# Attention stage of a two-layer hybrid step: softmax ahead of the recurrence's output, direction matrices summed, array halves alternated

**Profile.** The page is one execution under the profiler, slowest core; times in us unless marked ns, Lnnn a source line. Parts: engine busy times, 40 slices in busy tenths (PEclk is TensorE's granted clock), DMA queues, the critical chain, the costliest instruction groups (busy, mean ns, idle before and its releaser), DMA issues.

```text
span 918.0 us, 12933 instructions
## 1 busy us (share of the span) xinstructions
PE 858.4 (94%) x5610; PEld 550.1 (60%) x5610; DVE 231.0 (25%) x471; ACT 160.9 (18%) x301; POOL 31.8 (3%) x55
## 2 busy tenths in 40 slices
PE   5699999899979999999997999999879999999997
PEld 4486767687655544555444788878655553555434
DVE  1234512510551000110002445392341001010003
ACT  3235211421331000000001211400221000000001
POOL 5000000011010000000000000000010000000000
PEclk9799999989999999999999999999999999999999
DMA  9995674842748999999999973544639999999991
GB/s 318 387 356 185 243 282 167 330 165 55 320 200 361 426 421 428 429 429 428 429 428 388 386 274 118 200 167 168 262 121 411 430 423 423 431 429 428 431 427 55
DMA packets 59969, 292.73 MB, mean 319 GB/s; under 512 B 2962, under 2 KB 5127, under 8 KB 47573
## 3 DMA queue, kind: packets, MB, share of 16 engines
q1 hardware_dynamic: 57908, 289.96, 79.0%
q10 hardware_dynamic: 1248, 1.08, 0.4%
q0 software_dynamic: 768, 1.04, 0.4%
HBM read 290.36 MB, written 1.70 MB: 318 GB/s over the span
## 4 chain that ended last, share of the span: by engine, by line
PE 73%; DMA 17%; DVE 5%; ACT 2%; issue 1%; SPq 0%; POOL 0%; DVEq 0%; POOLq 0%
PE ps L1624 20%; DMA ring<-in_moe_w_up 14%; PE ps L1647 8%; PE ps L1740 8%; PE ps L1301 6%; PE ps L1611 4%; PE ps L1664 4%; PE ps L1307 4%; PE ps L1259 4%; PE ps L1435 3%; PE ps L1516 3%; DMA ring<-in_mod_w 3%; PE ps L1238 1%; PE ps L1527 1%; DMA ring<-in_hy_conv_w 1%
## 5 line engine op out<-in xcount | busy, mean ns | idle before, releaser
L1624 PE MATMUL ps<-ring,arena 128*64 128x512 f32 x1024 | 224.0, 593 | 5.1 <-DMA ring<-in_moe_w_up 3.4
L1624 PEld LDWEIGHTS ps<-ring,arena 128*64 128x64 f32 x1024 | 77.0, 137 | 147.7 <-issue 145.7
L1647 PE MATMUL ps<-ring,arena 128*64 128x512 f32 x512 | 113.4, 595 | 1.1 <-ACT arena L723 1.1
L1740 PE MATMUL ps<-hT,ring 128*128 128x256 f32 x384 | 84.1, 380 | 0.3 <-ACT modT L579 0.3
L1740 PEld LDWEIGHTS ps<-hT,ring 128*128 128x128 f32 x384 | 72.6, 190 | 11.4 <-issue 1.2
L1647 PEld LDWEIGHTS ps<-ring,arena 128*64 128x64 f32 x512 | 36.2, 137 | 66.4 <-issue 63.2
L1105 DVE TENSOR_TENSOR arena<-ps,arena 128x256 f32<-128x256 f32 x32 | 18.2, 609 | 217.8 <-PE ps L1624 217.8
L1259 PE MATMUL ps<-ring,csil 128*32 128x128 f32 x1536 | 53.8, 299 | 15.5 <-DMA ring<-in_mod_w 5.7
L1611 PE MATMUL ps<-arena 128*128 (+1 forms) x512 | 63.2, 285 | 4.6 <-DVE arena L1087 4.6
L1611 PEld LDWEIGHTS ps<-arena 128*128 128x128 f32 x512 | 61.7, 201 | 4.8 <-DVE arena L1087 4.8
L1301 PE MATMUL ps<-hT,ring 128*128 128x256 f32 x256 | 59.8, 394 | 3.2 <-ACT hT L523 3.2
(11 more groups left out here) (261 smaller groups left out, 674.7 us busy)
## 6 DMA issues: line engine op xcount, KB each, us to landing
ring<-in_moe_w_gate SPq DMA_DIRECT2D x32, 2048.0 KB, 14.1
ring<-in_moe_w_up SPq DMA_DIRECT2D x32, 2048.0 KB, 17.0
ring<-in_moe_w_down SPq DMA_DIRECT2D x32, 2048.0 KB, 12.3
ring<-in_mod_w SPq DMA_DIRECT2D x24, 2048.0 KB, 13.4
ring<-in_ab_in_w SPq DMA_DIRECT2D x6, 2048.0 KB, 19.1
ring<-in_hy_in_w SPq DMA_DIRECT2D x6, 2048.0 KB, 19.0
ring<-in_ab_out_w SPq DMA_DIRECT2D x2, 2048.0 KB, 11.7
ring<-in_hy_out_w SPq DMA_DIRECT2D x2, 2048.0 KB, 7.8
```

The lines of the kernel that those rows point to most:

```text
L1624: ins = mm(bank(4 + w)[e * 64:e * 64 + 64, :], xg[:, k, e * 64:e * 64 + 64], unit(n + 2 * w + e)[:, k, :], start=(k == 0), stop=(k == KD - 1))
L1647: ins = mm(bank(6 + half)[e * 64:e * 64 + 64, :], hidT[:, f, e * 64:e * 64 + 64], down_unit(n + 4 + e)[:, f, half * 512:half * 512 + 512], ...
L1740: ins = mm(bank(4 + j % 4)[:, 0:256], unit(n)[:, k, (j % 4) * 128:(j % 4) * 128 + 128], hk(k), start=(k == KORDER[0]), stop=(k == KORDER[-1]))
```

**Timings so far.**

| what | value |
|---|---|
| median of 3 runs | 920.76 us (918.22 to 920.92) |
| profiled execution, its own time | 919.97 us |
| its span | 918.0 us |
| granted TensorE clock, mean | 0.981 |
| TensorE matmul busy | 858.4 us (94%) |
| VectorE busy | 231.0 us (25%) |
| ScalarE busy | 160.9 us (18%) |
| chain that ended last | TensorE 73%, DMA 17%, VectorE 5%, ScalarE 2% |

**Reference program.**

```python
# A: 4 heads of a gated recurrence, forward and backward, in chunks of 64 tokens
att = einsum('bhnik,bhnjk->bhnij', qc * exp(b - b_mid), kc * exp(b_mid - b))
o_intra = einsum('bhnij,bhnjv->bhniv', where(causal, att, 0.0), vc)
o_inter = einsum('bhnik,bhnkv->bhniv', qc * exp(b), s_prev)
o = o_intra + o_inter               # forward and backward outputs are added,
                                    # then RMS-normed per head, times onorm_g, times the gate
# B: 8 query heads on 2 key heads; latent tokens also see 128 cached keys
p = softmax(einsum('bhgqd,bhkd->bhgqk', q, k) * hd ** -0.5)
out = einsum('bhgqk,bhkd->bhgqd', p, v)
# then: concat(A, B) @ w_out, residual, mixture of 16 experts, layer 1
```

**Modification.** The list is reordered from the first scores on. VectorE adds the backward matrices to the forward ones, and `o` multiplies by the sum alone. Gain and gate are multiplied onto `o` out of PSUM, into a spare tile; reciprocal and product with the norm follow from there, later in VectorE's order. `at`, `U` and `scores` alternate between the two halves of the array. A semaphore that nobody waits on is dropped, and its place in the list of names is taken by `d_og`.

```diff
-SCHED += [("U", 1, 1), ("R", 8), ("sc", 1), ("o",), ("S", 8), ("oss", 0), ("R", 9), ("oss", 1), ("S", 9), ("ex1",),
-          ("R", 12), ("pT", 1), ("S", 12), ("R", 13), ("sc", 0), ("op", 0), ("ex0",), ("pv", 1), ("S", 13), ("op", 1),
-          ("pT", 0), ("op", 2), ("oT", 1), ("hy", 0), ("op", 3), ("pv", 0), ("R", 14), ("sin",), ("op", 4), ("oT", 0),
-          ("op", 5), ("S", 14), ("hy", 1), ("op", 6), ("R", 15), ("op", 7), ("S", 15)]
+SCHED += [("U", 1, 1), ("R", 8), ("sc", 1), ("S", 8), ("R", 9), ("ex1",), ("S", 9), ("o",), ("oss", 0), ("sc", 0),
+          ("pT", 1), ("oss", 1), ("ex0",), ("pv", 1), ("R", 12), ("pT", 0), ("S", 12), ("R", 13), ("oT", 1), ("S", 13),
+          ("op", 0), ("hy", 0), ("pv", 0), ("op", 1), ("oT", 0), ("R", 14), ("sin",), ("op", 2), ("op", 3), ("op", 4),
+          ("S", 14), ("hy", 1), ("op", 5), ("op", 6), ("R", 15), ("op", 7), ("S", 15)]
...
                 ins.then_inc(q["d_att"], 1)
+            dve.wait_ge(q["d_att"], 2)
+            fwd, bwd = (att[d].rearrange("p (n t) -> p n t", t=T) for d in range(2))
+            for c in range(2):
+                rows, ts = slice(c * 64, c * 64 + 64), slice(c * 64, c * 64 + 64)
+                ins = v.tensor_tensor(fwd[rows, :, ts], fwd[rows, :, ts], bwd[rows, :, ts], ALU.add)
+            ins.then_inc(q["d_att"], 1)
...
-            for half in range(2):
-                dve.wait_ge(q["a_osqrt"], half + 1)
-                r = osd[:, half * 512:half * 512 + 512]
-                L(v.reciprocal(r, r))
-
-                L(v.tensor_tensor(r, bank(4 + half), r, ALU.mult))
             dve.wait_ge(q["a_proj"], 7)
+            dve.wait_ge(q["t_o"], 1)
+            dve.wait_ge(q["a_osq"], 2)
+            o4 = bank(4, 2).rearrange("p (s h t) -> p s h t", s=NS, h=HA)
+            og = A["q"].rearrange("p (s h t) -> p s h t", s=NS, h=HA)
             for h in range(HA):
-                r4 = osd.rearrange("p (s h t) -> p s h t", s=NS, h=HA)
-                ins = v.scalar_tensor_tensor(out=catT[:, h], in0=r4[:, :, h], scalar=V("onorm")[:, h:h + 1],
+                ins = v.scalar_tensor_tensor(out=og[:, :, h], in0=o4[:, :, h], scalar=V("onorm")[:, h:h + 1],
                                              in1=sga[:, h], op0=ALU.mult, op1=ALU.mult)
-            ins.then_inc(q["d_oA"], 1)
+            ins.then_inc(q["d_og"], 1)
+            score_max(0, 4, 2, 128, 56)
             dve.wait_ge(q["t_pT"], 1)
             v.tensor_copy(pT_s[:, 1024:2048], bank(2, 2)).then_inc(q["d_pT"], 1)
-            score_max(0, 4, 2, 128, 56)
+            for s in range(NS):
+                dve.wait_ge(q["a_osqrt"], s + 1)
+                r = osd[:, s * 512:s * 512 + 512]
+                L(v.reciprocal(r, r))
+                dve.wait_ge(q["d_og"], 1)
+                ins = v.tensor_tensor(catT[:, 0:HA, s, :], og[:, s], r.rearrange("p (h t) -> p h t", h=HA), ALU.mult)
+            ins.then_inc(q["d_oA"], 1)
...
-                for c in range(2):
-                    for s in range(NS):
-                        for h in range(HA):
-                            col = (s * HA + h) * 64
+                for s in range(NS):
+                    for h in range(HA):
+                        col = (s * HA + h) * 64
+                        for c in range(2):
                             ins = mm(bank(4 + d)[c * 64:c * 64 + 64, col:col + 64], Kd[:, h, s, c * 64:c * 64 + 64],
...
-                for c, b in [(first, 4), (second, 5)][:2 - s]:
-                    rows = slice(c * 64, c * 64 + 64)
-                    for h in range(HA):
+                for h in range(HA):
+                    for c, b in [(first, 4), (second, 5)][:2 - s]:
+                        rows = slice(c * 64, c * 64 + 64)
                         ins = mm(bank(b)[:, h * 128:h * 128 + 128], kT3[rows, h, :], vtm[rows, s, h, :],
...
+                pe.wait_ge(q["d_att"], 3)
                 for s in range(NS):
                     for h in range(HA):
                         o = bank(4 + s)[:, h * 128:h * 128 + 128]
-                        for d in range(2):
-                            mm(o, vtm[:, s, h, :], att[d].rearrange("p (s h t) -> p s h t", s=NS, h=HA)[:, s, h, :],
-                               start=(d == 0), stop=False)
+                        mm(o, vtm[:, s, h, :], att[0].rearrange("p (s h t) -> p s h t", s=NS, h=HA)[:, s, h, :],
+                           start=True, stop=False)
...
             def scores(s, banks, keys, nk):
-                for h in range(HB):
+                for h in [0, 4, 1, 5, 2, 6, 3, 7]:
...
                 elif what == "sc":
-                    pe.wait_ge(q["d_oA"], 1)
+                    pe.wait_ge(q["d_og"], 1)
+                    pe.wait_ge(q["a_osq"], 2)
                     scores(0, 4, kT[:, 0], 128)
```

More of the change, by code:

```diff
@@ L317, in build @@
             g_const g_rw g_fb t_rows d_rows t_xT a_xT d_xT a_cs a_sq t_ss a_sqrt d_h t_sel a_row a_mod
-            a_proj d_ef d_kk a_lf d_x1 a_ea a_eb d_kd d_x2 a_e2 d_aq d_q2 d_kc a_e3 a_e4
+            a_proj d_ef d_kk a_lf d_x1 a_ea a_eb d_kd d_x2 d_og d_aq d_q2 d_kc a_e3 a_e4
             d_xn a_h t_lrow a_lrow d_S g_sg t_att d_att t_kcT a_kcT t_U d_state t_o a_osq t_oss a_osqrt d_oA
@@ L660, in _ @@
                     act.wait_ge(q["d_x2"], d + 1)
-                    act_fn(A["tmp"], A["tmp"], ACT.Exp).then_inc(q["a_e2"], 1)
+                    act_fn(A["tmp"], A["tmp"], ACT.Exp)
                     act_fn(B[d], B[d], ACT.Exp).then_inc(q["a_e3"], 1)
```

**Predicted.** The prediction took TensorE to bound the kernel where the change acts. Its terms, 8.2 (waits and half clock) + 2.0 (sum) + 1.2 (scores) - 5.9 (new waits), gave 5.5 us less: 915.0 us, range 909.5 to 919.0.

**Effect.** Faster: a run takes 1.0% less time than it did.

The changed kernel takes 910.34 us (median of 6 runs, 909.68 to 913.45) against 920.83 us beside it (median of 6 runs, one of which took 5038.85 us). By the medians that is 10.5 us less. The ratio, taken over the fast runs alone and so without that one, is 0.9898, 95% interval 0.988 to 0.9916, or 9.4 us less (7.7 to 11.0). The profiled execution took 910.09 us, its span is 908.1 us and its mean granted clock 0.986 (before: 918.0 us, 0.981).

What follows compares the result with a forecast made beforehand.

Steps and rivals of the forecast that it cites:

- TensorE bounds the stage: Where the change acts, TensorE bounds and DMA is 0.21 busy, held by full weight slots; TensorE's gain reaches the end whole.
- The other alternations: Alternated halves outside the first scores were given nothing, since weight loads seemed to fill their time already.
- The first scores: Alternated halves should bring the scores from 2.96 us to about 1.8 us, a term of 1.2 us.
- Eight multiplications fewer: In the recurrence's output, summing the two matrices drops 8 of 16 within-chunk multiplications, about 0.25 us each: 2.0 us.
- The long wait for the exponentials: Transposes of the latent probabilities wait 3.02 us for exponentials; with the waits around it about 5.7 us idle goes.
- new ones of 5.9 us: New waits: about 1.1 us at S8, R9, S9, 2.2 at the second scores, 1.4 at the values, 1.2 at R13.
- 2.5 us of half clock behind the long wait: After the idle stretch a modulation row (3.64 us against 1.96) and the transposes ran slow; 2.5 us goes.
- The way to the other side: New waits of 2.2 and 1.4 us bring half clock through values and a modulation row, about 6 us: 921.5 us; slower 0.06.

Runs made afterwards that it cites:

- halves alone: The kernel before with only the three loops alternated between array halves (chunk matrices, chunk states, scores): 914.15 us beside 920.16, ratio 0.9942.
- order alone: The kernel before with the new order of steps and the gate from PSUM, no sum, no alternated halves: 918.51 us beside 920.48, ratio 0.9979.

**Why the forecast came out as it did.**

The forecast was 5.5 us less; 10.5 us were measured. The time of 910.34 us lies inside the range of 909.5 to 919.0, 0.8 us from its lower end. The main cause of the gain is the alternation of the array halves: with it alone the kernel before took 914.15 us instead of 920.16, and the changed kernel without it 916.39 instead of 910.3. It takes 3.9 us of TensorE's work away (chunk matrices 3.41 to 2.08 us, two groups of chunk states 1.71 to 1.16 each, scores 2.96 to 2.00 and 1.71 to 1.16). The rest of the gain is 1.8 us from the sum, about 0.5 us from the order, and, in the two profiled executions compared, 4.2 us of half clock (a granted clock of 0.50, 1.2 of 2.4 GHz) that one had and the other had not: 3.9 + 1.8 + 0.5 + 4.2 = 10.4. The forecast had in their place 1.2 for the alternation, 2.0 for the sum, 5.7 - 5.9 = -0.2 for the waits of the order, and 2.5 for half clock.

- *TensorE bounds the stage, and its gain reaches the end.* Right in the two profiled executions. The output projection's last run begins 10.3 us earlier, and the span ends 9.9 us earlier; DMA was 0.22 busy in the output projection, its queue waiting up to 29.8 us at a time for TensorE to free weight slots.
- *The other alternations (chunk matrices, chunk states, second scores) get nothing, "since weight loads seem to fill their time already."* This step failed. The 64 records of the chunk matrices took 53 ns each and their loads were busy nearly all that time, and I took the loads as the bound. They are not where the halves differ: with the halves alternated the same 64 loads were busy 1.95 us instead of 3.27, and the records fell with them. The four alternations given nothing brought 1.33 + 0.55 + 0.55 + 0.55 = 3.0 us. Each gained a factor of 1.5 to 1.6, not 2, because the loop before overlapped its halves already where it changed from one to the other. The Trainium skill's page "TensorEngine Tiling (Array Packing)", section "Key Properties", says that different tiles can load weights and multiply in parallel; the traces agree, 3.41 to 2.08 us.
- *The first scores, 2.96 to about 1.8 us, by alternated halves.* 2.00 us; the mechanism held, the term was 0.2 us too large.
- *Eight multiplications fewer by the sum of the two directions' matrices, 2.0 us.* Right: the output shrank by 1.9 us, and putting the second matrix back cost 1.8 us at full clock.
- *The long wait for the exponentials goes, with 5.7 us of waits in all, and new ones of 5.9 us come.* Right in kind: 3.02 us are gone, and 5.4 us in all (the rest, a wait of 0.26 us in the output projection, stayed at 0.25). The new waits came to 0.35 + 0.38 + 0.69 + 1.15 + 0.92 + 1.15 = 4.6 us. So the order saves about as much wait as it makes, and at full clock is worth 0.5 us; alone it gave 918.51 us beside 920.48, ratio 0.9979 (0.9953 to 1.0004).
- *2.5 us of half clock behind the long wait.* The size held for the one trace it was read from (0.92 + 0.15 + 1.68 us), but it was taken for a fixed price, and it is not one. With the alternation alone the same 3.03 us wait stood there in the profiled execution, the fastest of ten, and the clock stayed at 1.00: the modulation row behind it took 1.95 us, not 3.64. Another 1.42 us of half clock before, at the modulation row behind the last chunk states (3.38 us against 1.96), did not enter the forecast at all; the changed kernel lost it in one profiled execution (1.96 us) and had it in another (2.96 us), with the same 1.45 us wait before it in all three. That the two profiles compared differ by about as much as the medians is in part luck: with the second profile of the changed kernel the difference in half clock would be 2.6 us and not 4.2.
- *The way to the other side, half clock through the values and a modulation row for about 6 us.* It did not come in the changed kernel, but it is real: with the exponentials moved back behind the first root it cost 6.65 us beside 5.45 us of waits in the profiled execution, and the kernel took 923.60 us.

What stays open is how much of the medians' 10 us is clock, and which part of the change saves it. The mean granted clock rose from 0.980 (31 runs of the kernel before, 0.968 to 0.985) to 0.986; halves alone and order alone stood at 0.983 each. Time follows it: runs of the kernel before at 0.975 took 922 to 925 us, those at 0.983 to 0.985 took 917 to 921 us. A line through those 31 runs falls by 5.3 us per 0.01; by it the rise of 0.006 would be worth some 3 us, which is an estimate. It may be too high: in the two profiles 0.002 of the rise comes from the first 20 us, ahead of the change, where the clock reads 0.91 before and 1.00 after although TensorE was busy longer after (10.63 us against 9.67).

The first 16 transposes of the kernel take 3.65 us where 16 such transposes at full clock take 1.97, and the same modulation row took 1.96 and 2.96 us in two executions of the changed kernel. The Trainium skill's page "TensorE: Matmul & The Clock Gate", section "Part 1: The HAM clock gate", says that the throttled clock is the default, which activity releases, and that one kernel's count of slow multiplications differs from run to run; these traces agree.

**What to carry to other kernels.**

Where a matrix multiplication fills only half of the array's rows or columns, issue the two halves alternately: the work is the same and took 0.61 to 0.68 of the time here, whether the half was of rows or of columns. Before crediting a reordering with the half clock behind a wait, look at the same row in several executions; price the waits and the work at full clock first, and give the clock a chance, not a sum. A wait taken away by a new order is worth only what is left after the waits that the order creates: here 5.4 us of waits went, 4.6 us came, and about 0.5 us stayed at full clock.

**What the runs showed that was not expected.**

- Half clock fell behind waits as short as 1.45 us (a modulation row of 2.96, 3.38 or 3.48 us, against 1.96) and behind 0.69 and 1.16 us in a row of short steps, while a wait of 3.03 us passed without it. With the exponentials moved back behind the first root, waits of 4.12 and 2.25 us together brought 6.65 us of it, and all ten runs of that kernel had a mean clock of 0.977 or less.
- Work on different array halves overlaps by the order of issue alone: the 64 weight loads of the chunk matrices, busy 3.27 us with one half after the other, took 1.95 us alternated, and even the unalternated loop overlapped its halves for a few records at each change from one to the other.
